# Expert weights in five buffers instead of three, with five experts at fixed places

## What was changed

There are now five weight buffers. The fourth gate and up lie in the turned rows of the routing stage (hT), the fifth gate in the first LayerNorm's parameters, its up behind the expert stage's own tiles, and the two new down buffers in the tiles of the routing masks. The routing stage loads all of expert 3 and the gate of expert 4 as these areas come free; the expert stage begins by loading the up and down of expert 4. Five experts have fixed places, 16 turns have 128 slots and 48 have 64, and a refill now goes to the expert five turns on.

```diff
-FIXED = 3
+FIXED = 5
+WBUF = 5
-WIDE = [0, 1, 2] + [7 + 5 * n for n in range(11)]
+WIDE = [0, 1, 2, 3, 4] + [7 + 5 * n for n in range(11)]
...
+        gate4 = KD * NTOK + NTILE * D
+        wgu.append(hT.rearrange("p k n -> p (k n)")[:, 0:KD * 2 * DE].rearrange("p (a k n) -> p a k n", a=2, k=KD))
+        wgu.append(arena[:, gate4:gate4 + 2 * (d.at - gate4)].rearrange("p (a x) -> p a x", a=2)[:, :, 0:2 * D].rearrange("p a (k n) -> p a k n", k=KD))
+        wde += [arena[:, 2 * n * D:2 * (n + 1) * D].rearrange("p (k n) -> p k n", k=2) for n in range(2)]
...
             first_weights(2)
-            sp.wait_ge(first_in, 16 * 9)
+            sp.wait_ge(x1_ready, NTILE)
+            first_part(4, 0)
+            sp.wait_ge(s_gu_banked, NTILE)
+            first_part(3, 0)
+            first_part(3, 1)
+            sp.wait_ge(parts_ready, 1)
+            first_down(3)
+            sp.wait_ge(first_in, 16 * 13)
...
             def refill(i, b):
                 sp.wait_ge(gu_banked, i + 1)
-                e = sp.value_load(expert_ids[0:1, bass.ds(i + 3, 1)], min_val=0, max_val=NE - 1)
+                e = sp.value_load(expert_ids[0:1, bass.ds(i + WBUF, 1)], min_val=0, max_val=NE - 1)
...
-            with sp.Fori(0, (NE - 3) // 3) as it:
-                for b in range(3):
-                    refill(3 * it + b, b)
-            refill(NE - 4, 0)
+            sp.dma_start(wgu[4][:, 1], io["w_exp_up"][0, 4].rearrange("(p k) n -> p k n", p=P)).then_inc(we_in[4], 16)
+            sp.dma_start(wde[4], io["w_exp_down"][0, 4].rearrange("(p k) n -> p k n", p=P)).then_inc(wd_in[4], 16)
+            whole = (NE - WBUF) // WBUF
+            with sp.Fori(0, whole) as it:
+                for b in range(WBUF):
+                    refill(WBUF * it + b, b)
+            for i in range(WBUF * whole, NE - WBUF):
+                refill(i, i % WBUF)
...
             def gate_up(i):
-                b = i % 3
-                if i >= 3:
-                    pe.wait_ge(we_in[b], 32 * (i // 3))
+                b = i % WBUF
+                if i >= 4:
+                    pe.wait_ge(we_in[b], 32 * (i // WBUF) + (16 if b == 4 else 0))
```

More of the change, by code:

```diff
@@ L479, in build @@
         ys = [d(D), d(D)]
-        assert d.at <= ARENA - 2 * (KD * 2 * DE + 2 * D)
+        assert d.at + 2 * D <= ARENA - 2 * (KD * 2 * DE + 2 * D)
+        gate4 = KD * NTOK + NTILE * D
+        wgu.append(hT.rearrange("p k n -> p (k n)")[:, 0:KD * 2 * DE].rearrange("p (a k n) -> p a k n", a=2, k=KD))
+        wgu.append(arena[:, gate4:gate4 + 2 * (d.at - gate4)].rearrange("p (a x) -> p a x", a=2)[:, :, 0:2 * D].rearrange("p a (k n) -> p a k n", k=KD))
+        wde += [arena[:, 2 * n * D:2 * (n + 1) * D].rearrange("p (k n) -> p k n", k=2) for n in range(2)]
         d.at = keep_d
@@ L2451, in _, with first_part, first_down @@
             sp.dma_start(shd, io["w_sh_down"][0].rearrange("(k p) n -> p k n", p=P)).then_inc(sh_in, 16)
+            def first_part(i, n):
+                name = ("w_exp_gate", "w_exp_up")[n]
+                sp.dma_start(wgu[i][:, n], io[name][0, i].rearrange("(p k) n -> p k n", p=P)).then_inc(first_in, 16)
+            def first_down(i):
+                sp.dma_start(wde[i], io["w_exp_down"][0, i].rearrange("(p k) n -> p k n", p=P)).then_inc(first_in, 16)
             def first_weights(i):
-                for n, name in enumerate(("w_exp_gate", "w_exp_up")):
-                    sp.dma_start(wgu[i][:, n], io[name][0, i].rearrange("(p k) n -> p k n", p=P)).then_inc(first_in, 16)
-                sp.dma_start(wde[i], io["w_exp_down"][0, i].rearrange("(p k) n -> p k n", p=P)).then_inc(first_in, 16)
+                first_part(i, 0)
+                first_part(i, 1)
+                first_down(i)
             first_weights(0)
@@ L2824, in build @@
         end_block()
-        we_in = [sem(f"we_in{n}") for n in range(3)]
-        wd_in = [sem(f"wd_in{n}") for n in range(3)]
+        we_in = [sem(f"we_in{n}") for n in range(WBUF)]
+        wd_in = [sem(f"wd_in{n}") for n in range(WBUF)]
         xg_in = [sem(f"xg_in{n}") for n in range(3)]
@@ L2970, in down @@
             def down(i):
-                b = i % 3
-                if i >= 3:
-                    pe.wait_ge(wd_in[b], 16 * (i // 3))
+                b = i % WBUF
+                if i >= 4:
+                    pe.wait_ge(wd_in[b], 16 * (i // WBUF) + (16 if b == 4 else 0))
                 pe.wait_ge(ht_saved, i + 1)
```

## The program it belongs to

```python
scores = sigmoid(xt @ w_router)                 # 544 tokens x 64 experts
_, idx = top_k(group_limited(scores + b_router), 6)
wts = take(scores, idx); wts = wts / sum(wts) * 2.5
for e in range(64):                             # tokens of expert e, in blocks
    hb = silu(xb @ w_gate[e]) * (xb @ w_up[e])  # 1024 -> 256
    y  = hb @ w_down[e]                         # 256 -> 1024
routed = segment_sum(y * weight)                # back to the tokens
out = layer_norm(alpha * x + routed + shared_expert(xt))
```

## Baseline

| what | value |
|---|---|
| median of 3 runs | 2108.2 us (2105.03 to 2110.88) |
| profiled execution | 2111.77 us, span 2109.9 us |
| TensorE (PE) busy over the span | 1894.4 us (90%) |
| expert stage, first to last TensorE work | about 1463 to 2048 us |
| weights and other direct loads in 1400 to 2050 us | 192.76 MB |
| indirect gathers and scatters in 1400 to 2050 us | 26.65 MB |
| DMA share and rate, 1400 to 1440 us | 0.05, 22 GB/s |
| DMA share and rate, 1480 to 1490 us | 0.36, 152 GB/s |

### Profiler output for the unedited kernel

How to read it: one execution, slowest core, us unless ns; L and a number is a source line. 1 busy time by engine, 2 the same in 40 slices (tenths; PEclk the granted TensorE clock), 3 DMA queues, 4 the chain that set the end, 5 groups by cost and what they waited for, 6 DMA issues and landing times. The chain is left out here.

```text
span 2109.9 us, 26852 instructions
## 1 busy us (share of the span) xinstructions
PE 1894.4 (90%) x9994; PEld 1227.8 (58%) x9994; DVE 801.1 (38%) x1734; ACT 731.7 (35%) x1573; POOL 382.2 (18%) x386
## 2 busy tenths in 40 slices
PE   7999999999999998897899887997988898888875
PEld 6477877877877877554444544443544555444542
DVE  1134544544544311866664321354222222222218
ACT  1224334334334224876786342220111122111120
POOL 0010110110110112622122240000222222222210
PEclk9999999999999999997999698998999999999997
DMA  7033121121121143521013444410899999999967
GB/s 211 0 94 120 44 62 53 32 62 53 33 61 53 31 117 89 160 89 30 1 41 92 140 146 177 192 73 12 310 416 399 386 413 400 393 397 386 381 262 296
DMA packets 153533, 353.83 MB, mean 168 GB/s; under 512 B 21915, under 2 KB 106948, under 8 KB 127426
## 3 DMA queue, kind: packets, MB, share of 16 engines
q1 hardware_dynamic: 131138, 291.83, 37.4%
q0 software_dynamic: 22272, 60.33, 8.5%
HBM read 334.63 MB, written 35.79 MB: 176 GB/s over the span
## 5 line engine op out<-in xcount | busy, mean ns | idle before, releaser
L741 PE MATMUL bank<-xT,arena 128*128 128x272 f32 x1536 | 398.4, 402 | 5.1 <-ACT arena L984 5.1
L741 PEld LDWEIGHTS bank<-xT,arena 128*128 128x128 f32 x1536 | 280.1, 193 | 57.8 <-issue 10.4
L1148 POOL TENSOR_TENSOR arena<-arena 128x512 f32<-128x512 f32 x48 | 60.7, 1264 | 594.4 <-DVE arena L1226 492.2
L2900 POOL DMA_INDIRECT y_rows<-arena,rows_i x64 | 85.5, 1336 | 394.5 <-DVE rows_i L3057 244.9
L2955 PE MATMUL bank<-arena 128*64 128x256 f32 x1056 | 125.5, 391 | 28.1 <-issue 15.5
L2955 PEld LDWEIGHTS bank<-arena 128*64 128x64 f32 x1056 | 86.2, 141 | 55.9 <-issue 20.9
L3081 DVE SCALAR_TENSOR_TENSOR arena<-arena,bank 64x256 f32<-64x256 f32 x50 | 33.7, 675 | 206.9 <-ACT arena L3024 206.9
L2952 PE MATMUL bank<-arena 128*128 128x512 f32 x160 | 81.6, 669 | 17.7 <-DMA arena<-in_w_exp_up 14.7
L1604 PE MATMUL bank<-arena 128*128 128x384 f32 (+3 forms) x256 | 87.4, 467 | 8.3 <-DVE arena L2241 7.4
L3024 ACT ACTIVATE arena<-bank 64x256 f32<-64x256 f32 x50 | 18.9, 377 | 212.6 <-PE bank L2955 212.6
L2955 PE MATMUL bank<-xT,arena 128*64 128x256 f32 x544 | 67.0, 402 | 16.1 <-DMA xT<-in_w_exp_up 8.1
(11 more groups left out here) (569 smaller groups left out, 3515.6 us busy)
## 6 DMA issues: line engine op xcount, KB each, us to landing
arena<-in_w_exp_gate SPq DMA_DIRECT2D x43, 1024.0 KB, 10.5
arena<-in_w_exp_up SPq DMA_DIRECT2D x43, 1024.0 KB, 16.4
arena<-in_w_exp_down SPq DMA_DIRECT2D x43, 1024.0 KB, 11.8
arena<-in_w_in SPq DMA_DIRECT2D x56, 512.0 KB, 3.9
xT<-in_w_exp_gate SPq DMA_DIRECT2D x21, 1024.0 KB
xT<-in_w_exp_up SPq DMA_DIRECT2D x21, 1024.0 KB
kvt<-in_w_exp_down SPq DMA_DIRECT2D x21, 1024.0 KB, 12.2
out<-arena SPq DMA_DIRECT2D x12, 512.0 KB, 3.5
```

What stands on the lines that cost most here:

```text
L741: last = mm(banks[2 * (i % 2) + half][:, 0:HALF], wh[blk % RING][:, k, :], xT[:, k, half * HALF:(half + 1) * HALF], start=(k == 0), stop=( ...
L1148: last = nc.gpsimd.tensor_tensor(MT[lv % 2], LT[:, 0:4], levels[:, lv:lv + 1, :].to_broadcast([P, 4, P]), ALU.mult)
L2900: nc.gpsimd.indirect_dma_start(out=y_rows if wide else y_halves, out_offset=bass.IndirectOffsetOnAxis(ap=rows_i[:, i % 6, 1:2], axis=0), i ...
```

## A guess before measuring

The weight stream was taken to bound the expert stage, TensorE close behind. Fewer refills, less a later start, gave 10 us and a fuller queue another 10 us: 2089 us predicted, range 2075 to 2102.

## Timing with the edit

The kernel needs nearly the same time, 0.44% less.

The kernel after takes 2098.94 us (median of 5 runs, 2098.14 to 2103.58), against 2109.53 us for the kernel before in the same series (median of 5, 2105.03 to 2111.49). The ratio is 0.9956, with an interval of 0.9946 to 0.9967: 0.44% faster, about half of what was forecast.

A forecast was written before the change was run, and what follows sets the result against it.

The forecast's parts named there:

- What bounds the stage: Expert stage: the weight stream sets the pace, DMA engines 0.98 busy at 394 GB/s, with TensorE close behind.
- TensorE's own floor: Expert stage: TensorE's waits less 12.4 us for two wide turns put its limit near or below the stream's time.
- three groups of waits: Expert stage: TensorE's three longest groups of waits, all for up weights, 13.7 + 12.6 + 8.1 = 34.4 us.
- The later start and the two refills: Expert stage: saturated stream starts some 25 us later, two fewer refills in all; ends near 2027, not 2037 us: 10 us gained.
- the wide turns paid from TensorE's waits: Expert stage: two more turns of 128 slots cost TensorE 12.4 us, which it can pay from its waits.
- The loads moved ahead of the stage: End of the routing stage: 4.2 MB of expert weights load there and were expected to land before its barrier.
- The step that failed: Expert stage's weight stream: two more buffers fill its gaps, raising the rate from 394 to 403 GB/s, another 10 us gained.
- the theory that uneven rows alone withheld the missing gain: Expert stage: filled rows delay some DMA engines; spreading them cuts up-weight waits to under 12 us, kernel 8 to 15 us faster.
- The way to slower: Expert stage: two wide turns land wholly on the path, stream gains nothing from depth, about 2120 us; chance of slower 0.05.

## Looking back

### Why the prediction had the direction right and the size twice too large

The forecast was 2089 us, a gain of about 20 us: 10 us for fewer weights behind the saturated stream (already less its later start behind two more wide turns), and 10 us for a fuller queue, which was to raise the mean rate. The kernel gained 10.6 us by its medians (2109.53 to 2098.94 us), and 12.1 us in the expert stage (582.0 to 569.9 us, one profile of each).

**The main cause of the gain: with two more buffers, filled while the DMA had little else to do, TensorE waits for no up weights in the first 275.7 us of the stage.** Before, such waits began 68.3 us into it. The 25 turns from turn 7 (counted from 0) to turn 32 took 226.6 us before and 207.5 us after, close to the 204.7 us that they took with half of every refill left out, where nothing waited for weights. The kernel after reached turn 7 9.75 us later into the stage, because of the two wide turns, and turn 32 9.35 us earlier. In all, the waits for up weights fell from 42.2 to 24.8 us, and TensorE's granted clock over 1560 to 2000 us rose from 0.95 to 0.98 of full speed. Put as one sum: with half of every refill left out the stage took 543.2 us, which is TensorE's floor with 16 wide turns. The two added wide turns hold 11.0 us of TensorE's work (turn 7 began 67.3 us into the stage with them narrow, and 78.3 us with them wide and the weights out of the way), so the floor with 14 is about 532.2 us, an estimate. The stream made the stage 49.8 us late before and 26.7 us late after: 23.1 us of lateness went, and 11.0 us of work came, which leaves the 12.1 us.

**What bounds the stage: right, but read from the wrong number.** The forecast took the weight stream as the pace, with the DMA engines 0.98 busy. With half of every refill left out the stage was 26.7 us shorter, so the weights do set the pace; but their arrival is not what the mean share and rate of the DMA engines show, as the failed step below tells. TensorE's own floor was forecast near or below the time of the stream, from three groups of waits (34.4 us) with the fourth left out; it lay 38.8 us below the stage before (582.0 - 543.2), so this did no harm.

**The later start and the two refills: about right as one term.** 10 us were forecast, and 9.35 us of gain were there at turn 32, 1.1 us of them from a first product that ran at a lower clock before (9.84 against 8.70 us). No run changes this term alone, so the agreement is read from where in the stage the gain lies. The forecast also had the wide turns paid from TensorE's waits, except for the stream's later start: with experts 3 and 4 put back to turns of 64 slots the stage was 6.3 us shorter and the kernel 5.9 us faster, so the two wide turns took back about 6 us of a possible 18.4 us (582.0 - 563.6).

**The loads moved ahead of the stage: they landed in time, but are worth about 1 us at most.** The SyncE queue had the last of them 12.6 us before the barrier that ends the routing stage. With all of them put back to the start of the expert stage, that stage took 571.0 us instead of 569.9.

**The step that failed: 10 us more from the fuller queue, worked out from the mean rate.** The forecast took a higher mean rate for an earlier arrival of the weights. The mean rate did rise, even more than forecast (409 GB/s over 1560 to 2000 us, where 403 was assumed), and most of the stream ended 28 us earlier in the stage. But where both kernels wait for weights, from turn 32 to turn 57, the rate was 393 GB/s before and 404 after, 2.8% more, and the 25 turns took 225.93 and 224.63 us, 0.6% less. The gain behind turn 32 came to 2.7 us in all, in place of the 10. A load is ready when its last part has landed. At the end of the stage the share of busy DMA engines fell to 0.48 and then to 0.2 to 0.35 for some 20 us, and in this stretch TensorE was still waiting for the up weights of the last turns; the last gate and up product began only 12.1 us earlier. This reads as engines that finish early having run ahead through the deep queue. The Trainium skill, "DMA: Bandwidth & Descriptors", section "Why a DMA increments its semaphore by 16 and not by 1", says that a DMA runs on up to 16 engines that finish independently, and that only the full count means that all of the data has landed; the trace agrees, with waits of 2.30 us before 2014.92 and 1.49 us before 2031.32 us while shares of 0.48 and 0.20 of the engines were busy.

With the queue held to two experts' loads, the rate was 394 GB/s again, there was hardly a tail, the bulk ended about 25 us later, and the last gate and up product began 7.4 us later. At turn 32 that kernel was only 2.3 us behind, 1.3 of it from a first product at a lower clock, so the gain up to there does not come from the depth. Its stage was 579.0 us, so in that profile the depth was worth up to 9.1 us; but its 25 turns from turn 32 on took 228.8 us, longer than with three buffers, so this queue was held tighter than before the change, and the timed runs (2094.91 to 2110.76 us) do not confirm the size. What is shown is that the depth gave the kernel after little over the three buffers behind turn 32, and that the mean ran ahead of the last part by about 16 us (28 - 12); its exact worth is not settled.

**Why weights land late: settled in part.** Filled slots lay in the lowest partitions of each turn. Dealing them evenly over the partitions, with nothing else changed, made the expert stage 7.3 us shorter with five buffers (the kernel took 2085.71 us) and 14.6 us shorter with three (2095.13 us). The 25 turns from turn 32 on took 218.3 us with five buffers and 218.8 us with three, against 224.6 and 225.9 us with the rows uneven. So the pace of the weights depends on where the rows lie, by 3%, and hardly on the number of buffers; three buffers gain more from the even rows because they wait for weights in more turns. That the uneven rows make single DMA engines late is the likely way, but no view shows the engines one by one. A tail of some 16 us remained with the rows spread, and the theory that uneven rows alone withheld the missing gain fell: with them out of the way five buffers were ahead of three by 4.8 us of stage only (9.4 us by the medians). The Trainium skill, "DMA: Bandwidth & Descriptors", section "Latency and other measured facts", reports that two of the 16 engines are usually slower in traces, with an uncertain cause; no run here can show that, as the profile does not number the engines.

**The way to slower did not come**: a time of about 2120 us needed the wide turns wholly on the path and a stream that gains nothing. The wide turns cost 6.3 us of stage, and TensorE's waits for up weights fell by 17.4 us (42.2 to 24.8).

### What to carry to other kernels

Price a stream of loads by when the last part of each load lands, not by the mean share or rate of the DMA engines: here a deeper queue raised the mean rate by 2.8% and the pace of the waiting turns by 0.6%. The time between two turns that both wait for weights shows that pace, and a stretch at the end with a low DMA share hints at how far some engines had run ahead. More buffers are a reserve that is filled once and used up once: they moved the first wait for weights from 68.3 to 275.7 us into the stage, and hardly changed the pace behind it. Look at which partitions an indirect gather or scatter fills; one table of constants that dealt the filled rows evenly took 14.6 us off a stage of 582 us with three buffers and 7.3 us with five. An extra buffer is worth most where the DMA would otherwise be idle; loading it even earlier than that was worth about 1 us.

### What the runs showed of the hardware that was not expected

The issue of a load became slow once the queue was deep: the SyncE instruction took 377 ns at the median before, and 2084 ns (at most 5206) for the largest group of up loads after. With five buffers and the queue held to two experts' loads it was 377 ns again, so the slow issue goes with the depth of the queue. A load's time from issue to landing rose from 16.4 to 29.9 us with the same size of load, and fell to 13.7 us when the queue was capped.

With five buffers the last weight load of the stage was issued at 2004.7 us, the DMA share fell from 0.98 to 0.48 at 2012 us, and the last up weights landed near 2031 us. By this reading some DMA engines of one core were done about 20 us ahead of others, after a stage in which all of them together were counted as fully busy (share 1.01).

The place of the filled rows in an indirect gather or scatter changed the pace of the weight loads that run beside it: 25 turns that wait for weights took 224.6 us with the filled rows in the lowest partitions and 218.3 us with the same rows spread.
